# Score pieces joined in every second unit, more key and query tiles among the attention's side tiles, and score banks for the last side tiles

### What is the reference?

```python
h = rms_norm(x, g_pre)                       # x: (4, 4096, 1024)
proj = h @ w_in                              # 1024 -> 6144
q, k, v, z_a, cb, cc, cx, z_c, ga, gc = split(proj)
s = einsum('bhmqd,bhmkd->bhmqk', q, k) * 64 ** -0.5    # 4 heads, 2 maps, d = 64
p = softmax(causal(s - slopes * dist))
o = einsum('bhqk,bhke->bhqe', p[:, :, 0] - lam * p[:, :, 1], v)
y_attn = (rms_norm(o, subln_gain) * 0.8 * silu(z_a)) @ w_attn_o
u = causal_depthwise_conv(cc * cx, conv_w)             # width 3
y_conv = (cb * u * silu(z_c)) @ w_conv_o
y = sigmoid(ga + b_a) * y_attn + sigmoid(gc + b_c) * y_conv
out = x + rms_norm(y @ w_out, g_post)
```

### What does the change do?

`WHOLE_OF = (1, 2)` makes every even unit "whole": the model holds back its first score piece until the exponential of the piece before it is done, so that both pieces can be issued one after the other. The first stage keeps 21 key and query tiles (those of head 0 and the keys of the other blocks whose input isn't kept), and 27 become side tiles, ordered by head; the weights of heads 2 and 3 come through the ring of weight buffers. When the exponentials are through, side tiles may use banks 0 to 3 beside bank 7. The model's estimate of a score piece is 0.21 us more where it follows other work.

```diff
-KQ_FIRST = True
+WHOLE_OF = (1, 2)
+KQ_QUOTA = 0.85
+def whole(n):
+    return n % WHOLE_OF[1] < WHOLE_OF[0]
 def key_query_steps():
...
-        quota += 0.0 if n < 4 else 1.0 if kd == 1 else 2.0
+        quota += 0.0 if n < 4 else KQ_QUOTA
...
         elif i % 4 == 3:
-            waiting += [("k", kd, i // 4, h) for h in range(4)]
-            if kd == 1:
-                waiting += [("q", 0, i // 4, h) for h in range(4)]
+            t = i // 4
+            if kd == 0:
+                waiting.append(("k", 0, t, 0))
+            else:
+                waiting += [("k", 1, t, h) for h in range(4) if t < 3 or h == 0] + [("q", 0, t, 0)]
+def late_tiles():
+    out = []
+    for h in range(1, 4):
+        out += [("k", 1, 3, h)] + [("k", 0, t, h) for t in range(4)] + [("q", 0, t, h) for t in S_ORDER]
+    return out
+KQ_RING = {("k", 2): 0, ("q", 2): 1, ("k", 3): 2, ("q", 3): 3}
 # deal(): scores
+                if p == PIECES_OF[n][0] and len(PIECES_OF[n]) == 2 and p and whole(n):
+                    prior.append(("exp", p - 1))
-                late = [x for x in KQ_LATE if x[3] == h]
+                late = [x for x in KQ_LATE if x[3] == h and (x[0] == "k" or x[2] == s)]
...
-                did("pe", pick, len(kds) * (0.04 + 0.0535 * ncols(n)))
+                mode = 0.0 if order["pe"] and order["pe"][-1][0] == "qk" else 0.21
+                did("pe", pick, mode + len(kds) * 0.0535 * ncols(n))
 # deal(): side tiles
-        if kq and KQ_FIRST:
-            return kq[0]
...
+        if kq:
+            w = KQ_RING.get((kq[0][1], kq[0][4]))
+            return kq[0] if w is None or end["w", w] <= now else None
...
+            if len(bank_free) == 1 and nx["exp"] == len(PIECES):
+                bank_free.update({b: end["exp", len(PIECES) - 1] for b in range(4)})
 # tensor_program
             def side_step(i, k):
                 x = SIDES[i]
-                bk = 7
-                if k == 0 and i:
-                    pe.wait_ge(s_out, i)
+                bk = SIDE_BANK[i]
+                if k == 0:
+                    earlier = [j for j in range(i) if SIDE_BANK[j] == bk]
+                    if earlier:
+                        pe.wait_ge(s_out, earlier[-1] + 1)
+                    elif bk < 4:
+                        pe.wait_ge(s_prob, len(PIECES))
...
```

More of the change, by code:

```diff
@@ L123, in key_query_steps @@
         if kd == 2:
-            waiting.sort(key=lambda x: (x[3], x[0] != "q"))
-            while waiting[0][3] == 0:
-                steps[n].append(waiting.pop(0))
+            steps[n] += waiting
         elif i % 4 == 3:
-            waiting += [("k", kd, i // 4, h) for h in range(4)]
-            if kd == 1:
-                waiting += [("q", 0, i // 4, h) for h in range(4)]
-    return steps, waiting
-KQ_STEPS, KQ_LATE = key_query_steps()
+            t = i // 4
[3 more added lines that the diff above has]
+                waiting += [("k", 1, t, h) for h in range(4) if t < 3 or h == 0] + [("q", 0, t, 0)]
+    return steps
+def late_tiles():
[3 more added lines that the diff above has]
+    return out
+KQ_STEPS, KQ_LATE = key_query_steps(), late_tiles()
 KQ_EARLY = [x for step in KQ_STEPS for x in step]
+KQ_RING = {("k", 2): 0, ("q", 2): 1, ("k", 3): 2, ("q", 3): 3}
+CONV_W = 4
+MERGE_W = 20
 SIDE_STEPS = {"kq": 8, "z": 8, "halo": 2, "cc": 8, "cx": 8, "cb": 8, "zc": 8, "tr": 1}
@@ L172, in deal @@
     cur = None
-    bank_free = 0.0
+    bank_free = {7: 0.0}
+    banks = []
     total_side = sum(SIDE_STEPS[x[0]] * SIDE_MM[x[0]] for x in kq + conv) + NG * (1.83 + 0.23)
@@ L181, in deal @@
     wneed = {"cc": 0, "cx": 1, "cb": 2, "zc": 3}
-    for w in range(6):
-        end["w", w] = -20.0
-    nx["w"] = 6
+    for w in range(NR):
+        end["w", w] = 7.0 + w
+    end["wz"] = 6.0
     def av_of_unit(n):
@@ L197, in side_pick @@
         z = nx["z"]
-        if z < NG and (z <= g + Z_AHEAD) and (z < NZ or ("gate", z - NZ, 3) in end):
+        if z < NG and (z <= g + Z_AHEAD) and (z < NZ or ("gate", z - NZ, 3) in end) and now >= end["wz"]:
             return ("z", z)
+        if kq:
+            w = KQ_RING.get((kq[0][1], kq[0][4]))
+            return kq[0] if w is None or end["w", w] <= now else None
         if nx["conv"] < len(conv):
@@ L204, in side_pick @@
                     return None
-                ws = (4 * x[1], 4 * x[1] + 1)
+                ws = (CONV_W + 4 * x[1], CONV_W + 4 * x[1] + 1)
             else:
-                ws = (4 * x[1] + wneed[x[0]],)
+                ws = (CONV_W + 4 * x[1] + wneed[x[0]],)
             t = when(*[("w", w) for w in ws])
@@ L249, in deal @@
                     cands.append((t, 1.5, ("avm", avm[0])))
-            x = None
+            if len(bank_free) == 1 and nx["exp"] == len(PIECES):
+                bank_free.update({b: end["exp", len(PIECES) - 1] for b in range(4)})
             if cur is not None:
                 cands.append((0.0, 1, ("side",)))
-            elif now >= bank_free:
+            elif now >= min(bank_free.values()):
                 x = side_pick(now)
@@ L256, in deal @@
                     cands.append((0.0, 1, ("open", x)))
-            elif bank_free < 1e8:
-                cands.append((bank_free, 9, None))
+            elif min(bank_free.values()) < 1e8:
+                cands.append((min(bank_free.values()), 9, None))
             ready = [c for c in cands if c[0] <= now and c[2]]
@@ L316, in deal @@
                     sides.append(x)
+                    banks.append(min(bank_free, key=lambda b: (bank_free[b], -b)))
+                    bank_free[banks[-1]] = 1e9
                 x, k = cur
@@ L324, in deal @@
                     cur = None
-                    bank_free = 1e9
                     end["full", len(sides) - 1] = end[item]
@@ L431, in deal @@
                     cands.append((t, rank, item, cost))
-            first_out = [x for x in vec if x[0] == "out"]
-            cands = [c for c in cands if c[2][0] != "out" or c[2] == first_out[0]]
+            heads = {}
+            for x in vec:
+                heads.setdefault(x[0], x)
+            cands = [c for c in cands if c[2] == heads[c[2][0]]]
             ready = [c for c in cands if c[0] <= now]
@@ L445, in deal @@
                 x = sides[item[1]]
-                bank_free = end[item]
+                bank_free[banks[item[1]]] = end[item]
                 if x[0] == "kq":
@@ L461, in deal @@
                 if x[0] in wneed and x[2] == 3:
-                    w = 4 * x[1] + wneed[x[0]] + 6
-                    if w < 24:
-                        pool_q.append(("w", w))
+                    pool_q.append(("w", CONV_W + 4 * x[1] + wneed[x[0]] + NR))
+                if x[0] == "kq" and x[4] > 1 and x == ("kq", *[y for y in KQ_LATE if (y[0], y[3]) == (x[1], x[4])][-1]):
+                    pool_q.append(("w", KQ_RING[x[1], x[4]] + NR))
             elif kind == "epi":
@@ L481, in deal @@
             t = when(*need)
-            if t is not None:
+            if t is not None and item == [x for x in pool_q if x[0] == item[0]][0]:
                 cands.append((t, item, cost))
@@ L493, in deal @@
             end[item] += 7.0
-    return order, sides, clock
+    return order, sides, banks
 def tanh_slot(x):
-    return x[1] % 2 if x[0] == "z" else x[2] % 2
+    return 2 + x[1] % 2 if x[0] == "z" else x[2] % 2
 class Once:
@@ L537, in build_program @@
     out_own = nc.dram_tensor("out_own", [NOWN, D], F32, kind="ExternalOutput").ap()
-    order, SIDES, _ = deal()
+    order, SIDES, SIDE_BANK = deal()
     side_at = {x: i for i, x in enumerate(SIDES)}
@@ L552, in build_program @@
     w_order = []
+    for h in (2, 3):
+        w_order += [4 + h, h]
     for c in range(4):
@@ L647, in build_program @@
         zr = [reg(take(2 * K), 2 * K, F32) for _ in range(2)]
+        tt += [reg(take(2 * K), 2 * K, F32) for _ in range(2)]
         assert o <= ARENA_BYTES, o
@@ L870, in kq_step @@
             def kq_step(what, kd, t, h, bk, kc):
-                w = wk[h] if what == "k" else wq[h]
+                if (what, h) in KQ_RING and (what, kd, t, h) in KQ_LATE:
+                    w = ring[KQ_RING[what, h]]
+                else:
+                    w = wk[h] if what == "k" else wq[h]
                 rhs = hTo[:, kc, t * 512:(t + 1) * 512] if kd == 0 else hTp[t % 2][:, kc, :]
@@ L905, in scores @@
                 for what, kd, t, hh in KQ_LATE:
-                    if hh == h:
+                    if hh == h and (what == "k" or t == s):
                         pe.wait_ge(s_out, side_at["kq", what, kd, t, hh] + 1)
@@ L941, in side_step @@
                 x = SIDES[i]
-                bk = 7
-                if k == 0 and i:
-                    pe.wait_ge(s_out, i)
+                bk = SIDE_BANK[i]
[5 more added lines that the diff above has]
+                        pe.wait_ge(s_prob, len(PIECES))
                 if x[0] == "kq":
+                    if (x[1], x[4]) in KQ_RING:
+                        pe.wait_ge(d_ring[KQ_RING[x[1], x[4]]], 16)
```

(31 more changed lines are left out.)

### What does the profiler show before the change?

One profiled execution on the slowest core, in us unless ns is written; L12 is line 12 of the kernel. 1 busy time (PEld: TensorE's weight loads), 2 busy tenths in 40 slices (PEclk: granted clock), 3 DMA queues, 4 the chain that ended last, 5 costly groups with the idle time before them and its releaser, 6 DMA issues.

```text
span 815.8 us, 16332 instructions; the slowest of 8 cores (811.2 to 815.8 us)
## 1 busy us (share of the span) xinstructions
PE 779.4 (96%) x5900; PEld 407.5 (50%) x5900; DVE 377.9 (46%) x834; ACT 439.6 (54%) x796; POOL 129.8 (16%) x157
## 2 busy tenths in 40 slices
PE   5899999999999999999999999999799999999996
PEld 2454555446555565655555565655344444444442
DVE  3656555513553735537355553646522222222344
ACT  2444454377677687776876687677122222222433
POOL 1100000100000100001000100001133333322564
PEclk9999999999999999999999999999999999999999
DMA  8974330260001010000100101001472222220596
GB/s 193 244 201 129 104 114 24 45 112 2 1 2 28 2 24 5 2 14 15 27 2 2 27 2 27 2 1 28 69 165 38 39 39 39 39 40 1 185 299 238
DMA packets 18560, 52.42 MB, mean 64 GB/s; under 512 B 2705, under 2 KB 3089, under 8 KB 18226
## 3 DMA queue, kind: packets, MB, share of 16 engines
q0 software_dynamic: 7776, 16.78, 13.4%
q1 hardware_dynamic: 10562, 34.34, 12.9%
q10 hardware_dynamic: 144, 0.26, 0.1%
HBM read 59.76 MB, written 8.39 MB: 84 GB/s over the span
## 4 chain that ended last, share of the span: by engine, by line
PE 92%; DVE 3%; DMA 2%; issue 1%; ACT 1%; DVEq 0%; POOL 0%; ACTq 0%; POOLq 0%
PE psum L935 15%; PE psum L970 15%; PE psum L998 14%; PE psum L918 10%; PE psum L873 10%; PE psum L867 7%; PE psum L1030 7%; PE psum L1013 7%; PE psum L953 4%; PE psum L855 2%; DMA arena<-w_wide 2%; PE psum L965 1%; DVE arena L1302 0%; ACT arena L1087 0%; DVE arena L1306 0%
## 5 line engine op out<-in xcount | busy, mean ns | idle before, releaser
L1072 ACT ACTIVATE arena<-psum 128x256 bf16<-128x256 f32 (+2 forms) x504 | 283.6, 643 | 95.0 <-PE psum L935 68.2
L935 PE MATMUL psum<-arena 128*128 128x130 bf16 x2176 | 152.8, 220 | 1.8 <-DVE arena L1306 1.0
L935 PEld LDWEIGHTS psum<-arena 128*128 128x128 bf16 x2176 | 128.4, 98 | 32.9 <-issue 22.5
L970 PE MATMUL psum<-arena 128*128 128x512 bf16 x512 | 140.4, 385 | 4.2 <-DVE arena L1228 2.2
L998 PE MATMUL psum<-arena 128*128 128x512 bf16 x512 | 118.1, 385 | 0.0
L918 PE MATMUL psum<-arena 64*128 64x512 bf16 (+3 forms) x640 | 108.6, 353 | 5.6 <-ACT arena L1072 4.8
L1102 ACT ACTIVATE arena<-psum,arena 128x512 f32<-128x512 f32 x64 | 44.0, 687 | 126.9 <-PE psum L998 126.9
L1361 DVE SCALAR_TENSOR_TENSOR arena<-arena,psum 128x512 f32<-128x512 f32 x64 | 44.0, 687 | 124.8 <-PE psum L1013 124.8
L873 PE MATMUL psum<-arena 128*128 128x512 bf16 x384 | 89.8, 379 | 0.0
L998 PEld LDWEIGHTS psum<-arena 128*128 128x128 bf16 x512 | 50.6, 99 | 62.0 <-issue 4.2
L867 PE MATMUL psum<-arena 128*128 128x512 bf16 x256 | 64.0, 394 | 6.3 <-DVE arena L1162 5.5
(11 more groups left out here) (91 smaller groups left out, 632.6 us busy)
## 6 DMA issues: line engine op xcount, KB each, us to landing
arena<-x_perm SPq DMA_DIRECT2D x48, 512.0 KB, 5.4
arena<-w_chunk POOLq DMA_DIRECT2D x40, 256.0 KB, 5.2
out_own<-arena SPq DMA_DIRECT2D x15, 512.0 KB, 4.1
arena<-w_y POOLq DMA_DIRECT2D x8, 256.0 KB, 6.2
arena<-wo_r POOLq DMA_DIRECT2D x1, 2048.0 KB, 20.0
arena<-w_wide POOLq DMA_DIRECT2D x4, 256.0 KB, 10.6
arena<-w_wide POOLq DMA_DIRECT2D x1, 1024.0 KB, 13.8
arena<-gpost SPq DMA_DIRECT2D x1, 512.0 KB, 6.3
```

Of the source, the lines that this page charges most:

```text
L935: mm = engine.matmul(acc, lhsT=PT[n % NPT][:, 2 * kd + m, cb * 128:(cb + 1) * 128], rhs=V[:, kd * 16 + j, h, :], start=(opened.get(bk) != ...
L970: mm = engine.matmul(bank(bk), lhsT=ring[w % NR][:, k, :], rhs=hTo[:, k, t * 512:(t + 1) * 512], start=(k == 0), stop=(k == KC - 1))
L1072: ins = engine.activation(out=PT[n % NPT][:, a0:a1, c0 * 128:c1 * 128], in_=psum[:, a0:a1, c0 * 128:c1 * 128], func=AF.Exp, bias=bias, sca ...
```

### How long did it take before?

| | |
|---|---|
| time, median of 3 runs | 817.65 us |
| profiled execution: its time, and the span of its slowest core | 817.37 us, 815.8 us |
| TensorE busy (PE) | 779.4 us, 96% of the span |
| ScalarE busy (ACT) | 439.6 us, 54%; exponentials (L1072) 283.6 us |
| VectorE busy (DVE) | 377.9 us, 46% |
| chain that ended last | PE 92%, DVE 3%, DMA 2% |
| 150 to 300 us | PE 146.75, ACT 104.58, DVE 69.31 us busy, granted clock 0.99 |
| 300 to 450 us | PE 145.35, ACT 111.45, DVE 79.31 us busy, granted clock 1.00 |
| 560 to 640 us | PE 74.49 us busy, granted clock 0.97 |

### What was expected?

TensorE, busy 96% of the span, was taken to bound the kernel; -13.5 (joint issue) + 2 (waiting) + 5 (first-stage idle) - 3 (score banks) = -9.5 us gave 808 us, range 799 to 815.

### Did it help?

Run time stayed within half a per cent, up by 0.33%.

The changed kernel takes 820.1 us (median of 14 runs, 818.64 to 820.78), the kernel before 817.4 us beside it. The ratio is 1.0033, with a 95% interval of 1.0024 to 1.0042: a third of a per cent slower. The profiled execution took 820.3 us; its slowest core is core 5 with a span of 818.7 us, and the mean span of the eight cores rose by 2.6 us, from 813.7 to 816.3.

A forecast was written before the change was run, and what follows sets the result against it.

The forecast's parts named there:

- these tiles were its filler: First 60 us, already with 13.6 us of idle TensorE: moving 21 key and query tiles out adds 5 us idle.
- The sum: Whole kernel: -13.5 joint issue, +2 waiting, +5 first-stage idle, -3 score banks, giving -9.5 us, so 808 us.
- the 38.6 us: Projections to attention: 168 matmuls of 21 tiles at 0.23 us move; TensorE work unchanged, so near zero by itself.
- The joint issue: Attention: every second unit's score pieces put together, about 13.5 us less TensorE time, some 2 us more waiting for exponentials.
- 72 trips into the score shape: Attention: mode changes dropped by joining pieces in half of 144 units, near 0.19 us each, about 13.5 us.
- The score banks: Attention and tail: remove side tiles' wait for VectorE and a little behind, 2.2 us, say 3 with the tail.
- Attention and tail together: Attention and tail: +24.1 us by the sum, 35.6 from moved tiles and banks, 11.5 off by joint issue.
- The named way to the other side: Attention: joint issue chains scores and exponentials, 72 waits of 0.4 us add 29 us, about 833 us; over 2% slower 0.05.

The follow-up runs named there:

- the mended order: Changed kernel, first stage only: at most one key or query tile behind a block, transposes ahead of values from block 4, lambda setup last; 811.12 us, ratio to before 0.9932.

### Why was the prediction wrong?

The kernel came out 0.3% slower where 1.2% faster was forecast. The main cause: the first stage gave up 36.3 us of TensorE work (168 matmuls of 0.216 us) and became only 21.7 us shorter, while the attention, which took that work, paid for all of it. 14.6 us were lost in the first stage, and the 12.6 us that issuing the score pieces jointly gains don't cover them (stage times and gains here are means of the eight cores, kernel times those of the slowest). With the tiles moved and the score banks in place, but no score pieces joined, the kernel took 833.46 us; with the pieces joined alone, 812.5 and 812.8 us. With the same work in the first stage but its order mended, the stage ended 9.8 us earlier (1.1 of them stood before the new order could act) and the kernel was 0.7% faster than before; the mended order wasn't run on the kernel before, which it might help too.

- **The step that failed** is "these tiles were its filler: I add 5 us of idle there". The mechanism was named, its size was not: 14.6 us and not 5. The sum took the stage to shrink by 38.6 - 5 = 33.6 us; it shrank by 21.7. That miss of 11.9 us is nearly all of the miss of the sum (-9.5 forecast, +2.6 measured on the mean core). The 5 us stood beside the 13.6 us of idle in the first 60 us, and no working led from one to the other; the 38.6 us were taken at 0.23 us a matmul, where one in a long train costs 0.216.
- **What the 5 us should have come from** is the time of a block without a tile. TensorE's transposes and values of a block take 2.17 us, and 3.90 with one tile. From block 10 on, a block costs VectorE 2.66 us (copy, values, reciprocal, norm), so a block without a tile makes TensorE the one that waits. Up to block 9, where the program puts a block's values ahead of the next transposes, TensorE waits some 1.2 us for the copy, and a block without a tile takes 3.53 us. Taking the only tile out of a block so saves 1.24 or 0.37 us, and not 1.73. The starts of VectorE's copies, with 1.73 us allowed for each tile taken out ahead of them, place the 14.6 us: 0.6 ahead of block 4, 6.1 in blocks 4 to 9, 5.0 in blocks 10 to 29 and 2.9 behind them.
- **The tiles that were left stood in bunches.** Of 33 blocks, 12 had tiles behind them, up to four, and 21 had none, because the quota went on growing while no tile was ready and then let several go at once. With the quota at one a block and capped at one, so that at most one tile stands behind a block up to the last, the stage ended 6.0 us earlier and the kernel took 813.8 us.
- **Rows show 9.7 us of the loss as idle time** (core 3: 14.8 to 24.5 us in the stage, 9.2 of it in the two waits for VectorE). The rest is longer busy time. Eight matmuls behind a wait of 2.88 us ran in 3.31 us and not in 1.89, with the granted clock at 0.82 over the last 9.3 us of the stage; and a train's last matmul shows about 0.16 us of its own that a following train would have covered (eight in 1.89 us, sixteen in 3.62). With the small lambda setup, which stood ahead of that wait, moved behind the last block and nothing else changed, the wait was 0.36 us, the eight matmuls took 1.89, the stage ended 3.6 us earlier and the kernel took 817.0 us. The two parts of the longer busy time were not split further.
- **The joint issue was right in size**, in part by luck: forecast 13.5 us less TensorE time and 2 us more waiting; against the changed kernel without it, TensorE was busy 15.0 us less and idle 1.6 us more on core 3, and the mean core ended 12.6 us earlier. The forecast had 72 trips into the score shape at 0.19 us, read from four rows. The program's fixed order has 212 trains of scores against 276 without the joint issue, so there were 64 trips, at about 15.0/64 = 0.23 us each: fewer and dearer. On the kernel before, 66 fewer trains saved 13.4 us on core 5, 0.20 us each. The Trainium skill says under "TensorEngine Tiling (Array Packing)", Tiling Modes, Key Properties, that changing the tiling mode drains TensorE; the trace agrees in so far as a trip into the 64-row shape and back cost 0.20 to 0.23 us.
- **What the prediction didn't see** is that the price of the joint issue depends on what else is in the kernel. On the kernel before, where the attention has 21 tiles less, the joint issue alone took 4.8 us off the mean core: TensorE was busy 13.4 us less on core 5 and idle 7.7 us more. Scores waited 8.8 us for exponentials in place of 4.8, and the last epilogue lay bare for 8.1 us in place of 3.6. In the changed kernel the same step raised the scores' waits from 2.1 to 3.8 us, and the last epilogue lay bare for 8.9 us with it and without it. That the moved tiles are what keeps the scores' waits short is likely, but not shown: the order of the side tiles and their banks differ too.
- **The score banks** were put at -3 us and gave none: 819.5 us without them and 820.1 with them. They let side tiles go ahead of the last products, and a wait of 8.9 us for the last epilogue took the place of many waits for VectorE. Attention and tail became 2.5 us shorter by that, but the first sixteen matmuls of the merge, right behind the long wait, took 5.84 us in place of 3.62, and the merge 2.1 us longer.
- **Attention and tail together** came out as forecast, +24.1 us by the sum and +24.4 measured, by luck: the moved tiles and the banks added 37.7 us where 35.6 were forecast, and the joint issue took 13.3 us off where 11.5 were forecast.
- **The named way to the other side**, scores and exponentials chained at 72 waits of 0.4 us, didn't happen: scores waited 3.8 us in all on the slowest core.

### What carries over to other kernels?

Work moved from one stage to another shortens the first only as far as TensorE was its limit: before taking filler out, price a unit of the loop without it, by the next engine's pace (here 2.66 us on VectorE against 2.17 on TensorE) or by the hand-over where the order is strict (here 3.53 us), and count how many units are left without filler. A quota that grows while nothing is ready releases work in bunches, and a bunch starves the other engine first (VectorE stood idle for 4.88 us behind four tiles) and TensorE afterwards; spreading the tiles was a one-line edit worth 6 us. A saving that leaves gaps (here scores issued together) has a price that depends on what else can fill them: measure it in the kernel that it will stand in.

### What did the runs show of the hardware?

At the end of the first stage TensorE had been idle for 2.88 us on all eight cores of the changed kernel, and the next eight matmuls took 3.01 to 3.54 us on each; where the wait was 1.41 or 0.36 us, they took 1.89. The window over that end, core 3 of the changed kernel:

```profile
133.00:142.30 9.30, 7.03 (x24) 2.69 (x25) 2.44 (x6) 1.22 (x3) 2.33 (x5) 0.82 1.01 192
```

The clock column is 0.82 over this stretch, a mixture of TensorE's two levels, 1.2 and 2.4 GHz. The Trainium skill, "TensorE: Matmul & The Clock Gate", Part 1, states that the clock passes at half rate by default and at full rate once TensorE is busy; these rows agree with the two levels, with 3.31 us beside 1.89 for the same eight matmuls. A gap in TensorE's work can so have a second price behind it: the same shows behind the wait of 8.9 us, where the first sixteen matmuls of the merge took 5.84 us on core 3 of the changed kernel, and sixteen in a steady train take 3.62. In the kernel before, behind a wait of 3.6 us at the same place, they took 5.18 to 5.30 us on seven cores and 3.61 on one; without the score banks, where the longest wait there was 1.9 us on core 3, they took 3.62 on all eight.
